# Rotary queries and keys projected channels-first in a decoder trunk, with half of three weight units' low parts on GpSimd

## The edit

Rotary queries and keys (units 2 to 5) are projected with `project_T`, so they land channels-first in ybank 0 to 3. ScalarE copies each bank to qk_raw (`rotary_out`, with the scale of the queries) and issues four transfers of 32 partitions that write the partner channels to qk_swap. VectorE multiplies qk_raw by the cosine into qT or kT (`rope_cos`), multiplies qk_swap by the signed sine and adds it (`rope_sin`). `rotated_T`, `rotated_out`, `rope` and their buffers go. The low part of units 7, 8 and 9 is made in halves, the first by VectorE (`shared_lo`), the second by GpSimd, and TensorE and the load into that slot wait for both. Six taps of the convolution move ahead of unit 6's low part. The table of constants is wider. Semaphore counts, views and waits that follow from this are left out below.

```diff
--- before.py
+++ after.py
@@ -108,9 +111,10 @@
     pos = np.arange(SEQ, dtype=np.float32)
     inv = (1.0 / (np.float32(10000.0) ** (np.arange(0, HD, 2, dtype=np.float32) / np.float32(HD)))).astype(np.float32)
     ang = (pos[:, None] * inv[None, :]).astype(np.float32)
-    cos = np.cos(ang).astype(np.float32).reshape(T, P, 32).transpose(1, 0, 2).reshape(P, -1)
-    sin = np.sin(ang).astype(np.float32)
-    sgn = np.concatenate([-sin, sin], axis=1).reshape(T, P, 64).transpose(1, 0, 2).reshape(P, -1)
+
+    cos = np.tile(np.cos(ang).astype(np.float32).T, (4, 1))
+    sin = np.sin(ang).astype(np.float32).T
+    sgn = np.concatenate([-sin, sin, -sin, sin], axis=0)
     q, k = np.arange(SEQ)[:, None], np.arange(SEQ)[None, :]
     causal = k <= q
     count = (causal & (q - k <= 128)).astype(int) + (causal & ((q - k) % 4 == 0)) + (causal & ((q - k) % 16 == 0))
@@ -165,9 +169,8 @@
         acc = sb("acc", [P, CB, SEQ])
         ya = sb("ya", [P, T, CONV_CH])
         yb = sb("yb", [P, T, CONV_CH])
-        rope_c = sb("rope_c", [P, DIL_H * HD])
-        rope_s = sb("rope_s", [P, DIL_H * HD])
-        qk = sb("qk", [P, 2, DIL_H * HD])
+        qk_raw = sb("qk_raw", [P, 2, DIL_H // 2, SEQ])
+        qk_swap = sb("qk_swap", [P, 2, DIL_H // 2, SEQ])
         qT = sb("qT", [P, DIL_H // 2, SEQ])
         kT = sb("kT", [P, DIL_H // 2, SEQ])
         cv = sb("cv", [P, T, DIL_H * HD])
...
@@ -353,6 +358,8 @@
 
             def load_unit(l, u, view, source):
                 wait_slot(l, BASE[1] + u)
+                if u - RING in POOL_UNITS:
+                    wait_apart(pool_shared, count(pool_shared, l, POOL_UNITS.index(u - RING) + 1))
                 k = source.shape[1] // 2
                 for j in range(2):
                     eng.dma_start(view[:, j * k:j * k + k, :], source[:, j * k:j * k + k, :])\
@@ -414,6 +421,12 @@
             def wait_unit(l, u):
 
                 eng.wait_ge(lo_done, unit_count(l, u) + RING)
+
+            def wait_mixer_unit(l, u):
+
+                wait_unit(l, BASE[1] + u)
+                if u in POOL_UNITS:
+                    eng.wait_ge(pool_shared, count(pool_shared, l, POOL_UNITS.index(u) + 1))
 
             def frees(first, signal):
 
@@ -649,7 +662,10 @@
                 n = p - fox * DIL_H // 2
                 qs, ks = (fqT, fkT) if fox else (qT, kT)
 
-                eng.wait_ge(qkT_ready, count(qkT_ready, l, 2 * T + 2 * fox))
+                if fox:
+                    eng.wait_ge(fqkT_ready, count(fqkT_ready, l, 2))
+                else:
+                    eng.wait_ge(rope_ready, count(rope_ready, l, 2))
 
 
                 for t, (cols, keys) in enumerate(((slice(0, P), P), (slice(P, CAUSAL), SEQ))):
...
@@ -774,18 +792,6 @@
                                     last_unit=unit_used if u == 11 and first else None)
                     if u < 14 and last:
                         m.then_inc(unit_used, 1)
-
-            def rotated_T(l, which, last_unit):
-
-                for n in which:
-
-                    eng.wait_ge(rope_ready, count(rope_ready, l, n + 1))
-                    if n == 1:
-                        eng.wait_ge(uT_ready, count(uT_ready, l, 1))
-                    if n >= 2:
-                        eng.wait_ge(qkT_ready, count(qkT_ready, l, n - 1))
-                    transposes(bank[3 - n % T], [qk[:, n % T, p * P:(p + 1) * P] for p in range(4)],
-                               last_unit if n % T == 0 else None).then_inc(qk_psum, 1)
 
             def mixer(l):
                 b = BASE[1]
@@ -803,18 +809,28 @@
                     eng.wait_ge(xT_ready, count(xT_ready, l, 4 + 2 * t + 2))
                     project(bank[t][:, :], 1, 1, t).then_inc(proj_done, 1)
 
-                def halves(u, dst, last_unit=None, between=None, at=None):
-
+
+                def halves(u, dst):
                     for half in range(2):
-                        wait_unit(l, b + u + half)
+                        wait_mixer_unit(l, u + half)
                         for t in range(T):
                             m = project(dst[t][:, :], (u + half) % RING, half, t,
-                                        last_unit=last_unit if half == t == 0 else None)
+                                        last_unit=unit_used if half == t == 0 else None)
                             if half == 1:
                                 m.then_inc(proj_done, 1)
                             if half == 0 and t == T - 1:
                                 m.then_inc(unit_used, 1)
-                            if half == 0 and t == at:
+
+                def halves_T(u, first_bank, between=None):
+                    for half in range(2):
+                        wait_unit(l, b + u + half)
+                        for m in range(4):
+                            e = project_T((u + half) % RING, half, m, unit_used if half == m == 0 else None, first_bank)
+                            if half == 1 and m % 2 == 1:
+                                e.then_inc(proj_done, 1)
+                            if half == 0 and m == 3:
+                                e.then_inc(unit_used, 1)
+                            if half == 0 and m == 1 and between is not None:
                                 between()
 
                 def conv_input_T():
@@ -822,16 +838,16 @@
                     transposes(bank[2], [conv_u[:, t, cb * P:(cb + 1) * P] for cb in range(CB) for t in range(T)])\
                         .then_inc(uT_psum, 1)
 
-                halves(2, ybank[0:2], unit_used, conv_input_T, 0)
-                halves(4, ybank[2:4], unit_used)
-                rotated_T(l, range(2), unit_used)
+                halves_T(2, 0, conv_input_T)
+                halves_T(4, 2)
 
                 wait_unit(l, b + 6)
                 for t in range(T):
-                    project(bank[t][:, 0:FVF], 6 % RING, 0, t, FVF, KT).then_inc(proj_done, 1)
-
-                eng.wait_ge(rope_mul, count(rope_mul, l, 2 * T))
-                halves(7, ybank[2:4], unit_used, lambda: rotated_T(l, range(2, 4), None), 1)
+                    project(bank[t][:, 0:FVF], 6 % RING, 0, t, FVF, KT,
+                            last_unit=unit_used if t == 0 else None).then_inc(proj_done, 1)
+
+                eng.wait_ge(qk_copied, count(qk_copied, l, 4))
+                halves(7, ybank[2:4])
 
                 eng.wait_ge(setup_done, 1)
                 for s in range(STEPS):
@@ -996,20 +1012,25 @@
                 eng.wait_ge(uT_psum, count(uT_psum, l, 1))
                 eng.activation(uT[:, :, CONV_K - 1:], bank[2][:, :].rearrange("p (c n) -> p c n", c=CB), ACT.Copy)\
                    .then_inc(uT_ready, 1)
+                def rotary_out(n):
+
+                    for i in range(2):
+                        eng.wait_ge(proj_done, count(proj_done, l, T * (n + 1) + i + 1))
+                        eng.activation(qk_raw[:, n, 2 * i:2 * i + 2, :],
+                                       ybank[2 * n + i][:, :].rearrange("p (k n) -> p k n", k=2), ACT.Copy,
+                                       scale=(-HD ** -0.5, 1.0)[n]).then_inc(qk_copied, 1)
+                    eng.wait_ge(qk_copied, count(qk_copied, l, 2 * n + 2))
+                    for g in range(4):
+                        to, of = 32 * g, 32 * (g + 1 - 2 * (g % 2))
+                        eng.dma_start(qk_swap[to:to + 32, n, :, :], qk_raw[of:of + 32, n, :, :])\
+                           .then_inc(swap_loaded[n], 16)
+
                 split_hi(l, b, 5)
                 split_hi(l, b, 6)
+                rotary_out(0)
                 split_hi(l, b, 7)
-
-                def rotated_out(n):
-                    t = n % T
-                    eng.wait_ge(qk_psum, count(qk_psum, l, n + 1))
-                    dst = (qT, kT)[n // T]
-                    eng.activation(dst[:, :, t * P:(t + 1) * P], bank[3 - t][:, :].rearrange("p (k n) -> p k n", k=4),
-                                   ACT.Copy, scale=-HD ** -0.5 if n < T else 1.0).then_inc(qkT_ready, 1)
-
-                rotated_out(0)
-                rotated_out(1)
                 split_hi(l, b, 8)
+                rotary_out(1)
                 for t in range(T):
 
                     eng.wait_ge(proj_done, count(proj_done, l, 3 * T + t + 1))
...
@@ -1132,6 +1151,14 @@
                 eng.wait_ge(hi_done, unit_count(l, u))
                 eng.tensor_tensor(w_lo[:, s, 0:UNIT // 2], raw[:, s, 0:UNIT // 2], w_hi[:, s, 0:UNIT // 2].bitcast(F32),
                                   ALU.subtract).then_inc(lo_half, 1)
+
+            def shared_lo(l, u):
+
+
+                s = u % RING
+                eng.wait_ge(hi_done, unit_count(l, BASE[1] + u))
+                eng.tensor_tensor(w_lo[:, s, 0:UNIT // 2], raw[:, s, 0:UNIT // 2], w_hi[:, s, 0:UNIT // 2].bitcast(F32),
+                                  ALU.subtract).then_inc(lo_done, 1)
 
             def layer_norm(l, j, next_unit):
 
@@ -1236,26 +1263,20 @@
                 eng.tensor_tensor(conv_u[:, t, :], bank[t][:, 0:CONV_CH], egate[:, t, :], ALU.mult)\
```

(88 more changed lines are left out.)

## The computation

```python
def rope(t, positions):
    inv = 1.0 / (ROPE_THETA ** (jnp.arange(0, HEAD_DIM, 2, dtype=jnp.float32) / HEAD_DIM))
    ang = positions.astype(jnp.float32)[:, None] * inv[None, :]
    ang = jnp.concatenate([ang, ang], axis=-1)
    cos = jnp.cos(ang).astype(t.dtype)
    sin = jnp.sin(ang).astype(t.dtype)
    t1, t2 = jnp.split(t, 2, axis=-1)
    return t * cos + jnp.concatenate([-t2, t1], axis=-1) * sin
...
def hybrid_mixer(x, w_in, w_o, f_bias, conv_w, conv_b, conv_g, conv_beta, positions):
    bsz, s_len, _ = x.shape
    proj = x @ w_in
    a_val, a_gate, bq, bk, bv, bf, cq, ck, cv = jnp.split(proj, SPLIT_POINTS, axis=-1)
...
    y_a = conv_module(a_val, a_gate, conv_w, conv_b, conv_g, conv_beta)
    y_b = forgetting_attention(heads(bq, FOX_HEADS), heads(bk, FOX_HEADS),
                               heads(bv, FOX_HEADS), bf, f_bias)
    qc = rope(heads(cq, DIL_HEADS), positions) * (HEAD_DIM ** -0.5)
    kc = rope(heads(ck, DIL_HEADS), positions)
    y_c = dilated_attention(qc, kc, heads(cv, DIL_HEADS))
    y = jnp.concatenate([y_a, merge(y_b), merge(y_c)], axis=-1)
    return y @ w_o
...
for l in range(DEPTH):
    h = layer_norm(ALPHA * h + 0.5 * swiglu_ffn(h, ffn_w_in[l, 0], ffn_w_out[l, 0]),
                   ln_g[l, 0], ln_b[l, 0])
    h = layer_norm(ALPHA * h + hybrid_mixer(h, w_in[l], w_o[l], forget_bias[l], conv_w[l],
                                            conv_b[l], conv_ln_g[l], conv_ln_b[l], positions),
                   ln_g[l, 1], ln_b[l, 1])
    h = layer_norm(ALPHA * h + 0.5 * swiglu_ffn(h, ffn_w_in[l, 1], ffn_w_out[l, 1]),
                   ln_g[l, 2], ln_b[l, 2])
```

## Where the time went without the edit

| what | value |
|---|---|
| median of 3 runs | 972.94 us (972.94 to 973.1) |
| the profiled execution's own time, and its span | 973.69 us, 971.7 us |
| TensorE (PE) busy | 959.7 us, 99% of the span |
| VectorE (DVE) busy | 660.4 us, 68% |
| ScalarE (ACT) busy | 508.0 us, 52% |
| GpSimd (POOL) busy | 29.1 us, 3% |
| GpSimd half-unit subtraction (L1440, 128x1024) | 5 times, mean 3872 ns |
| chain that ended last | PE 98%, DVE 1% |
| TensorE's granted clock | 0.999 over the span |
| DMA | 180.04 MB, mean 185 GB/s |

### Its profile

How to read it: one execution, slowest core, us unless ns; L and a number is a source line. 1 busy time by engine, 2 the same in 40 slices (tenths; PEclk the granted TensorE clock), 3 DMA queues, 4 the chain that set the end, 5 groups by cost and what they waited for, 6 DMA issues and landing times.

```text
span 971.7 us, 14470 instructions
## 1 busy us (share of the span) xinstructions
PE 959.7 (99%) x5135; PEld 809.3 (83%) x5135; DVE 660.4 (68%) x966; ACT 508.0 (52%) x688; POOL 29.1 (3%) x27
## 2 busy tenths in 40 slices
PE   8999999999999999999999999999999999999997
PEld 6888888888877888888888888888888788888885
DVE  5565656689998565655676565657999876565565
ACT  5645545455774555545455555544457655554541
POOL 0000000010001000000010000002000010000000
PEclk9999999999999999999999999999999999999999
DMA  9756556565324756657555655565743455655551
GB/s 300 241 180 209 180 190 234 193 216 176 131 87 150 234 180 191 197 176 236 172 195 174 210 178 191 196 220 175 238 165 110 120 199 176 195 194 176 199 187 43
DMA packets 123586, 180.04 MB, mean 185 GB/s; under 512 B 5793, under 2 KB 98081, under 8 KB 122785
## 3 DMA queue, kind: packets, MB, share of 16 engines
q1 hardware_dynamic: 123264, 178.91, 55.7%
q0 software_dynamic: 144, 0.62, 0.2%
q10 hardware_dynamic: 144, 0.07, 0.0%
HBM read 178.52 MB, written 1.05 MB: 185 GB/s over the span
## 4 chain that ended last, share of the span: by engine, by line
PE 98%; DVE 1%; ACT 0%; issue 0%; DVEq 0%
PE bank L534 30%; PE bank L538 16%; PE ybank L500 10%; PE ybank L506 10%; PE ybank L504 10%; PE bank L426 3%; PE bank L472 2%; PE bank L479 2%; PE bank L476 2%; PE ybank L472 2%; PE ybank L479 2%; PE ybank L476 2%; PE bank L658 1%; PE bank L725 1%; PE ybank L737 1%; PE ybank L741 1%
## 5 line engine op out<-in xcount | busy, mean ns | idle before, releaser
L1102 DVE TENSOR_TENSOR w_lo<-raw,w_hi 128x2048 fp32r<-128x2048 f32 (+1 forms) x155 | 355.2, 2291 | 238.5 <-ACT w_hi L876 238.5
L534 PE MATMUL bank<-xT,w_hi 128*128 128x512 f32 x1280 | 446.3, 392 | 0.0
L876 ACT ACTIVATE w_hi<-raw 128x2048 fp32r<-128x2048 f32 x160 | 305.7, 1911 | 251.1 <-PE bank L538 112.1
L538 PE MATMUL bank<-xT,w_lo 128*128 128x256 f32 x1280 | 359.6, 281 | 0.0
L534 PEld LDWEIGHTS bank<-xT,w_hi 128*128 128x128 f32 x1280 | 240.3, 188 | 52.6
L538 PEld LDWEIGHTS bank<-xT,w_lo 128*128 128x128 f32 x1280 | 240.9, 188 | 1.6
L500 PE MATMUL ybank<-w_hi,yT_hi 128*128 128x512 f32 x416 | 165.9, 399 | 0.3
L506 PE MATMUL ybank<-w_hi,yT_lo 128*128 128x512 f32 x416 | 162.9, 392 | 0.0
L504 PE MATMUL ybank<-w_lo,yT_hi 128*128 128x512 f32 x416 | 162.0, 389 | 0.0
L500 PEld LDWEIGHTS ybank<-w_hi,yT_hi 128*128 128x128 f32 x416 | 78.2, 188 | 18.2 <-issue 2.6
L506 PEld LDWEIGHTS ybank<-w_hi,yT_lo 128*128 128x128 f32 x416 | 77.9, 187 | 18.3
(11 more groups left out here) (127 smaller groups left out, 808.2 us busy)
## 6 DMA issues: line engine op xcount, KB each, us to landing
raw<-in_ffn_in SPq DMA_DIRECT2D x172, 512.0 KB, 4.6
raw<-in_ffn_out SPq DMA_DIRECT2D x88, 512.0 KB, 3.9
raw<-in_w_in SPq DMA_DIRECT2D x40, 512.0 KB, 4.5
raw<-in_w_o SPq DMA_DIRECT2D x16, 512.0 KB, 4.0
gb<-in_ln_gb SPq DMA_DIRECT2D x6, 1024.0 KB, 7.2
raw<-in_w_in SPq DMA_DIRECT2D x4, 520.0 KB, 6.3
raw<-in_ffn_in SPq DMA_DIRECT2D x8, 256.0 KB, 5.5
xn<-in_x SPq DMA_DIRECT2D x4, 256.0 KB, 4.4
```

Source lines behind the costliest of these rows:

```text
L534: m = eng.matmul(dst[:, :], wh[:, k, g, cols], xT[:, kk, :, :].rearrange("p a n -> p (a n)"), start=kk == 0, stop=False, skip_group_check= ...
L538: m = eng.matmul(dst[:, SEQ:2 * SEQ], wl[:, k, g, cols], xT_hi[:, kk, :], start=False, stop=kk == KT - 1, skip_group_check=True)
L876: eng.activation(w_hi[:, s, 0:width], raw[:, s, 0:width], ACT.Copy).then_inc(hi_done, 1)
L1102: eng.tensor_tensor(w_lo[:, s, 0:width], raw[:, s, 0:width], w_hi[:, s, 0:width].bitcast(F32), ALU.subtract).then_inc(lo_done, 1)
```

## Timing with the edit

The kernel now needs 0.62% more time.

The changed kernel took 979.13 us (median of 6 runs, 977.31 to 980.9), the kernel before 972.94 us: a ratio of 1.0062, 95% interval 1.0053 to 1.0072, so 6.2 us slower. The profiled execution took 980.9 us and its span is 979.1 us, 7.4 us more than before.

The account below looks back on a forecast made before the run. TensorE was taken to bound the kernel where the change acts: 3.5 us of transposes removed less 1.4 us of dearer matmuls saves 2.1 us, less 0.5 us of new waiting leaves 1.6 us: 971.3 us, range 970.3 to 973.4.

Parts of the forecast that it names:

- TensorE's balance is 2.1 us saved: Rotary projections, both layers: eight-transpose blocks removed save 3.5 us, 256-column matmuls cost 1.4 us more, so 2.1 us saved.
- Off that path, GpSimd's halves finish well ahead of TensorE's need: Low parts of units 7 to 9: GpSimd's 3.9 us halves would be done well before TensorE needs them.
- VectorE reaches the softmax about 1 us later: VectorE after the gate sums: about 2.3 us of rotary work added, 1.1 us of split removed, about 1 us later.
- the rotary term: VectorE after the gate sums: sine product and sum of the keys come in, about 2.3 us, an estimate.
- TensorE's term: At the softmax: TensorE was to arrive 1 us earlier.
- the term for the handed-over split: VectorE's late stretch: half of a split goes to GpSimd, taking 1.1 us off VectorE.
- 0.2 to 0.4 us of new waiting per layer: Around softmax and last taps: VectorE's 0.96 us wait absorbs about half the shift; new waiting totals 0.5 us.
- The partner channels land late: Transfers behind weight traffic delay rope_sin; TensorE waits 2 to 3 us per mixer, 975.5 us; slower by over 0.2%: 0.17.

## Looking back

### Why the prediction was wrong

The forecast was 971.3 us (970.3 to 973.4), from 2.1 us of TensorE work saved less 0.5 us of new waiting; measured were 979.13 us. The main cause is that GpSimd's halves block VectorE while it is on its way to the softmax: with them undone, and all else of the change kept, the kernel took 975.47 us, 3.7 us less. The rest of the miss is the rotary part's order on VectorE together with its transfers: with three convolution taps moved earlier and the keys' sine product moved last as well, it took 971.29 us, 4.2 us less again and what the forecast had.

- **"TensorE's balance is 2.1 us saved": right.** It came from four blocks of transposes at 0.87 us that fall away, less a dearer pace of the 256-column matmuls (0.119 us each). TensorE reached the first scores at 247.80 us instead of 248.88, 1.08 us earlier in the first mixer. With VectorE on time (no GpSimd halves, three taps earlier, the keys' sine product last) the whole kernel took 971.29 us against 973.07 us before, 1.8 us faster.

- **"Off that path, GpSimd's halves finish well ahead of TensorE's need": the step that failed.** They did finish in time; TensorE never waited for one. But the step put the cost of this overlap at nothing: it asked only who waits for GpSimd, not what GpSimd's work does to VectorE beside it. A VectorE instruction with both inputs in SBUF that met GpSimd's subtraction stood still for it: a half split took 3.42 us instead of 1.23, a sine product 2.03 instead of 1.21, ten taps 6.19 instead of 4.04. VectorE lost 5.2 us per mixer to save 3.2. With GpSimd subtracting a spare tile that nobody needs, the kernel took 981.15 us, 5.7 us more than with GpSimd idle. The Trainium skill states it in "SBUF — State Buffer", section "Who interferes with whom": a VectorE instruction with two SBUF inputs contends with a GpSimd instruction that reads SBUF. The traces agree, also in the exception: a VectorE product with one input from PSUM took 0.68 us in the middle of GpSimd's work, as without it. A sign of it was in the trace of the kernel before, where GpSimd already made five half units:

```profile
193.54 3.96 POOL L1440 TENSOR_TENSOR w_lo<-raw,w_hi 128x1024 fp32r<-128x1024 f32 x1 [1.45 <-ACT w_hi L876]
194.00 1.22 DVE L1133 TENSOR_TENSOR w_lo<-raw,w_hi 128x1024 fp32r<-128x1024 f32 x1
```

  GpSimd's half is listed with 3.96 us, though the same work took 2.40 us where VectorE did not hold it up; it ended 2.28 us after VectorE's half did. By these rows, the 3.9 us that the forecast took for GpSimd's work were in part standing. Convolution taps, splits and sums are all of the two-input kind, and they are what VectorE runs where the new halves fall.

- **"VectorE reaches the softmax about 1 us later": mis-sized.** It was 4.2 us later (first mask at 254.00 instead of 249.83). The sum was 2.3 us of rotary work that comes in, less 1.1 us of a split that goes. Without the GpSimd halves VectorE ended its last split before the softmax 2.3 us later than before, counted from the start of the rotary projections in each execution, with TensorE 1.05 us earlier at the scores. So the rotary term and TensorE's term were near; the term for the handed-over split was wrong even in sign, as the hand-over lost VectorE 2 us net per mixer.

- **"0.2 to 0.4 us of new waiting per layer": mis-sized, and looked for at the wrong place.** The forecast set VectorE's wait of 0.96 us ahead of the second mask against a shift of 2 us (VectorE 1 us later, TensorE 1 us earlier). That leaves 1 us, and it gave no reason why so much less would reach TensorE; it then watched the last taps, 0.15 us ahead of their transposes. Those taps kept their 0.15 us. The wait came in the first attention steps: the mask of the second pair came late, ScalarE's exponents waited for it, and the copy of the first pair's probabilities stood behind them in ScalarE's program, so TensorE's product with the values waited 2.2 us in each mixer, and 5.8 us in all with its neighbours. The shift was 5.2 us (4.2 and 1.06) against 0.96 us of slack ahead of that mask. GpSimd's halves alone, put into the kernel before, used up that slack and no more: the mask waited for nothing and came as long after the start of the rotary projections as before (49.68 us), and the kernel took 973.03 us against 972.97.

- **"The partner channels land late", the way to 975.5 us: a real part of the rest.** With GpSimd idle, taking the transfers out brought 975.47 down to 973.18 us, with 1.2 us less waiting of TensorE in the traces. They cost in two ways: late landing (2.3 to 6.8 us after the issue; with three convolution taps moved to an earlier place in VectorE's program, it waited 3.00 us for the keys' channels in the second mixer), and ScalarE's time: four issues in a row held it for 2.5 to 3.6 us in the first mixer, and the high part of unit 7 came later. With the transfers kept and only VectorE's order changed (three taps earlier, the keys' sine product last) the time fell to 971.29 us, so what they cost depended on that order. That the kernel without GpSimd's halves took 975.47 us, the very number of this way, is partly luck: TensorE waited 1.1 and 2.2 us there, and not 2 to 3 us in each mixer.

- **TensorE's clock was left out of the sum.** Behind the wait of the first mixer, with TensorE busy for 2.81 of 5 us, the granted clock averaged 0.83 from 260 to 270 us, between the two levels of 1.2 and 2.4 GHz; at 263.26 us eight products that are listed with 0.87 us before took 1.55. In the second mixer it was 0.95 and 0.71 in two such stretches. That is at most 10 x 0.17 = 1.7 us in each, an estimate from those stretches; by their starts, the 19 matmuls from these products on took 3.51 and 3.39 us instead of 1.96, 3.0 us more in both mixers. The clock did not fall behind every such wait: without GpSimd's halves, TensorE also waited 2.19 us in the second mixer, and the products behind it took 0.87 us in the traced execution. The one execution whose mean clock was 0.999 took 977.31 us; the five at 0.994 to 0.997 took 978.62 to 980.9.

Together, as an estimate for the profiled execution: 5.8 us of waits and 3.0 us of lower clock, less 2.1 us saved, are 6.7 us of the 7.4 by which its span grew. The two parts of the change do not add up: GpSimd's halves cost nothing in the kernel before and 3.7 us beside the rotary part, because that part had already used up VectorE's slack. What stays open is how the cost of the rotary part (2.5 us net, beside 2.1 us saved) divides between the landing of the transfers, their issue on ScalarE and VectorE's order; issuing them from another engine was not tried.

### What to carry to other kernels

Before work goes from VectorE to GpSimd, list what VectorE will run at that moment: if it is instructions with two SBUF inputs, the hand-over costs VectorE about as long as GpSimd works (2.2 us for 2.40 here), and pays only if that is less than the time taken off (1.07 us here). Where an engine off the critical path is busy nearly all the time, follow its program instruction by instruction to the next point where the critical engine needs it, in every in-order program between them, and compare the sum with the slack of that one wait. When a change shortens the critical engine and lengthens a neighbour, measure its parts alone: one part was harmless here by itself, because the slack was still there.

### What the runs showed of the hardware

- GpSimd's subtraction and a VectorE instruction with two SBUF inputs exclude each other per instruction, and in these rows the one under way keeps going: VectorE's half split at 228.28 us took its usual 1.23 us while GpSimd's half, begun at 228.32, took 3.44 instead of 2.40; at 234.02 us, behind GpSimd's start, VectorE's took 3.42.
- An instruction on 8 columns that takes 0.17 us took 1.60 us when it met GpSimd's subtraction: the loss (1.43 us) follows what is left of GpSimd's instruction (1.58 us), not the size of VectorE's.
- Issuing a transfer of 128 KB within SBUF held ScalarE for 0.51 to 1.55 us each (median 0.61, 16 issues), and the transfers landed 2.3 to 6.1 us after it, with 287 GB/s of transfers on average in the stretch in which the first four were issued.
